# Attention over pairs of key tiles, staged token tiles and a later modulation in a hybrid encoder block

## The diff under test

The first modulation now covers only the 4,096 columns of sh1 and sc1, in slices of 2,048 columns and four buffers. The first two own tiles are loaded, normalised and transposed before it. The other 8,192 columns are made during mixer B's attention, in 256 parts of 512 columns with two buffers. Token tiles go through a class that runs each step (load, square, scale, transpose, modulate, project, rotate, transpose heads) for another tile in every turn, and a unit's first tiles are started before the attention of the unit before it. Mixer B's attention takes two key tiles a step: two score matmuls, one exponential over 1,024 columns, two and two matmuls; scores run one step ahead, and all halves share one bank for the denominator, which is copied out before the reciprocal. The conversions of expert weights come earlier within the same stages. In the expert stage the gate column is copied to a small tile of its own.

```diff
+    acc = V(BIG, [128, 4096], F32)
     t_acc = T("acc")
-    stg_t = [T("stg0"), T("stg1")]
+    stg = [V(BIG + 16384 + i * 8192, [128, 2048], F32) for i in range(4)]
+    stg_t = [T("stg%d" % i) for i in range(4)]
...
+    def mod_part(bufs, bufs_t, a, a_t, k, col0, n):
+        i = stg_i[0] % len(bufs)
         stg_i[0] += 1
+        st = bufs[i]
+        P.dma("sp", "dx", st, w_ada[k * 128:(k + 1) * 128, col0:col0 + n], writes=[bufs_t[i]])
         if k == 0:
+            P.op("dve", lambda e: e.tensor_scalar(out=a, in0=st, scalar1=c_act[:, 0:1], scalar2=None, op0=ALU.mult),
+                 reads=[bufs_t[i], t_cact], writes=[a_t])
         else:
+            P.op("dve", lambda e: e.scalar_tensor_tensor(out=a, in0=st, scalar=c_act[:, k:k + 1], in1=a, op0=ALU.mult,
+                                                         op1=ALU.add),
+                 reads=[bufs_t[i], t_cact], writes=[a_t])
+
+    def mod_sum(a, a_t, c0, n, bank):
+        pm = pbank(bank)
...
-    for k in range(16):
-        for pc in range(4):
-            mod_chunk(0, k, pc)
-    mod_finish(0)
...
+    def mod_first():
+        for k in range(16):
+            for pc in range(2):
+                mod_part(stg, stg_t, acc[:, pc * 2048:(pc + 1) * 2048], t_acc, k, pc * 2048, 2048)
+        mod_sum(acc, t_acc, 0, 32, 7)
...
+    def own_turned(j):
+        p = p_load(xr[1024 + j * 128:1024 + (j + 1) * 128, :], 128)
+        p_square(p)
+        p_norm(p)
+        p_turn(p)
+        own_p.append(p)
+    own_turned(0)
+    own_turned(1)
+    mod_first()
     for j in range(8):
-        produce(xr[1024 + j * 128:1024 + (j + 1) * 128, :], 128, hT_own[:, :, j * 128:(j + 1) * 128], hto_t[j])
-        mod_h2_step(8)
+        p_mod(own_p[j], hT_own[:, :, j * 128:(j + 1) * 128], hto_t[j])
+        if j + 2 < 8:
+            own_turned(j + 2)
...
+        st["pre"], st["mid_a"], st["mid_b"] = pre, (lambda: None), mid_b
+        return st
...
-    def run_pipeline(tiles):
-        n_ = len(tiles)
-
-        def a1(i_):
-            if 0 <= i_ < n_ and tiles[i_][0] is not None:
-                tiles[i_][0][0]()
-
-        def a2(i_):
-            if 0 <= i_ < n_ and tiles[i_][0] is not None:
-                tiles[i_][0][1]()
-        a1(0)
-        a1(1)
-        a2(0)
-        for i_ in range(n_):
-            a1(i_ + 2)
-            a2(i_ + 1)
-            tiles[i_][1]()
-            if i_ > 0:
-                tiles[i_ - 1][2]()
-        if n_:
-            tiles[n_ - 1][2]()
...
+    class Staged:
+        def __init__(self, tiles):
+            self.tiles = tiles
+            self.p = {}
+            self.st = {}
+            self.t = -5
+        def made(self, i, fn):
+            if 0 <= i < len(self.tiles) and self.tiles[i][0] is not None:
+                if fn is p_load:
+                    self.p[i] = p_load(self.tiles[i][0], self.tiles[i][1])
+                else:
+                    fn(self.p[i])
+        def step(self):
+            t, n_ = self.t, len(self.tiles)
+            self.t += 1
+            if 0 <= t - 1 < n_:
+                self.st[t - 1]["mid_a"]()
+            self.made(t + 3, p_norm)
+            self.made(t + 2, p_turn)
+            self.made(t + 5, p_load)
+            self.made(t + 1, p_mod)
+            if 0 <= t < n_:
+                self.st[t] = self.tiles[t][2](self.p[t]["h"] if t in self.p else None)
+            if 0 <= t - 1 < n_:
+                self.st[t - 1]["mid_b"]()
+            self.made(t + 4, p_square)
+            if 0 <= t < n_:
+                self.st[t]["pre"]()
+            if 0 <= t - 1 < n_:
+                self.tiles[t - 1][3](*self.st[t - 1]["kb"])
+        def head(self):
+            while self.t < 0:
+                self.step()
+        def run(self):
+            while self.t <= len(self.tiles):
+                self.step()
...
+        g["run"].run()
+        kaT, t_ka, t_va, vslot, kstride = g["kaT"], g["t_ka"], g["t_va"], g["vslot"], g["kstride"]
+        if un + 1 < len(units):
+            plans[un + 1]["run"].head()
...
-            cast_early(20 + (j + 1) * 13 // 32, [t_kb[j]])
+            cast_early(20 + min(13, (j + 1) * 13 // 23), [t_kb[j]])
...
+    late_stg = [V(206336 + i * 2048, [128, 512], F32) for i in range(2)]
+    late_acc = [V(206336 + 4096, [128, 512], F32), V(EPB + 2048, [128, 512], F32)]
...
+    def late_parts(upto, sums):
+        while late[0] < min(upto, 256) and late[0] // 16 < late[1] + 2:
+            cc, k = late[0] // 16, late[0] % 16
+            mod_part(late_stg, late_stg_t, late_acc[cc % 2], late_acc_t[cc % 2], k, 4096 + cc * 512, 512)
+            late[0] += 1
+        if sums and late[1] < late[0] // 16:
+            cc = late[1]
+            mod_sum(late_acc[cc % 2], late_acc_t[cc % 2], 32 + cc * 4, 4, 6)
+            late[1] += 1
...
-        steps = [(hh, half, t) for hh in range(4) for half in range(2) for t in range(32)]
+        steps = [(hh, half, t) for hh in range(4) for half in range(2) for t in range(0, 32, 2)]
 
         def issue_S(si):
             hh, half, t = steps[si]
-            sbk = (0, 1, 7)[si % 3]
-            pi = si % 4
-            P.op("pe", lambda e: e.matmul(pbank(sbk), lhsT=kbT[:, kvh, t * 128:(t + 1) * 128],
-                                          rhs=qbT[:, hh, half * 512:(half + 1) * 512], start=True, stop=True),
-                 reads=[t_kb[t]] + tq[half * 4:half * 4 + 4], writes=[PB[sbk]])
-            P.op("act", lambda e: e.activation(out=ptb[pi], in_=pbank(sbk), func=AF.Exp, scale=SCALE),
-                 reads=[PB[sbk]], writes=[ptb_t[pi]])
+            pi = si % 2
+            sb = (0, 4)[pi]
+
+            def f(e):
+                ins = None
+                for u in range(2):
+                    ins = e.matmul(pbank(sb + u), lhsT=kbT[:, kvh, (t + u) * 128:(t + u + 1) * 128],
+                                   rhs=qbT[:, hh, half * 512:(half + 1) * 512], start=True, stop=True)
+                return ins
+            P.op("pe", f, reads=[t_kb[t], t_kb[t + 1]] + tq[half * 4:half * 4 + 4], writes=[PB[sb], PB[sb + 1]])
+            P.op("act", lambda e: e.activation(out=ptb[pi], in_=pbanks(sb, 2), func=AF.Exp, scale=SCALE),
+                 reads=[PB[sb], PB[sb + 1]], writes=[ptb_t[pi]])
 
         def issue_PV(si):
             hh, half, t = steps[si]
-            pi = si % 4
-            sel = (hh * 2 + half) % 2
-            ob, zb = 2 + sel, 4 + sel
+            pi = si % 2
+            ob, zb = 2 + (hh * 2 + half) % 2, 7
 
             def g(e):
-                e.matmul(pbank(ob), lhsT=vB[:, t, kvh * 128:(kvh + 1) * 128], rhs=ptb[pi], start=(t == 0),
-                         stop=(t == 31))
-                return e.matmul(pbank(zb), lhsT=ones_bf, rhs=ptb[pi], start=(t == 0), stop=(t == 31))
-            P.op("pe", g, reads=[ptb_t[pi], t_vb[t], t_const], writes=[PB[ob], PB[zb]])
-            if t == 31:
+                ins = None
+                for u in range(2):
+                    e.matmul(pbank(ob), lhsT=vB[:, t + u, kvh * 128:(kvh + 1) * 128], rhs=ptb[pi][:, u * 512:(u + 1) * 512],
+                             start=(t + u == 0), stop=(t + u == 31))
+                for u in range(2):
+                    ins = e.matmul(pbank(zb), lhsT=ones_bf, rhs=ptb[pi][:, u * 512:(u + 1) * 512], start=(t + u == 0),
+                                   stop=(t + u == 31))
+                return ins
+            P.op("pe", g, reads=[ptb_t[pi], t_vb[t], t_vb[t + 1], t_const], writes=[PB[ob], PB[zb]])
+            if t == 30:
                 head = kvh * 4 + hh
-                P.op("dve", lambda e: e.reciprocal(out=epb, in_=pbank(zb)), reads=[PB[zb]], writes=[t_epb])
+                P.op("dve", lambda e: e.tensor_copy(out=epb, in_=pbank(zb)), reads=[PB[zb]], writes=[t_epb])
+                P.op("dve", lambda e: e.reciprocal(out=epb, in_=epb), reads=[t_epb], writes=[t_epb])
                 P.op("dve", lambda e: e.tensor_tensor(out=obT[:, head, half * 512:(half + 1) * 512], in0=pbank(ob),
                                                       in1=epb, op=ALU.mult),
                      reads=[PB[ob], t_epb], writes=[t_ob[head * 2 + half]])
         inter_ops = []
+        done = {}
+
+        def made(i_):
+            st = done[i_] = inter[i_][2](None)
+            st["pre"]()
+            st["mid_a"]()
+            st["mid_b"]()
+
+        def finished(i_):
+            inter[i_][3](*done[i_]["kb"])
+        for i_ in range(len(inter or ())):
+            inter_ops.append(lambda i_=i_: made(i_))
+            if i_ > 0:
+                inter_ops.append(lambda i_=i_: finished(i_ - 1))
         if inter:
-            n_ = len(inter)
-            for i_ in range(n_):
-                inter_ops.append(inter[i_][1])
-                if i_ > 0:
-                    inter_ops.append(inter[i_ - 1][2])
-            inter_ops.append(inter[n_ - 1][2])
+            inter_ops.append(lambda: finished(len(inter) - 1))
         issue_S(0)
-        issue_S(1)
         for si in range(len(steps)):
```

(125 more changed lines are left out.)

322 lines of the change are left out of this document (139 added, 183 removed).

## What the kernel has to compute

```python
mod = silu(c) @ w_ada + b_ada                  # 2048 -> 6 x 2048
sh1, sc1, gt1, sh2, sc2, gt2 = split(mod, 6)
h = rmsnorm(x, g_attn) * (1 + sc1) + sh1       # needs sh1, sc1 alone
proj = h @ w_in                                # q, k, v of both mixers, and gates
y_a = mixer_a(...) @ w_a_up    # windows (128,1), (512,4), (2048,16), 4 heads each
y_b = mixer_b(...) @ w_b_up    # 16 query heads, 4 key heads, all 4096 keys:
                               # softmax(q k^T * 128**-0.5) v, q and k normalised, rotated
merged = sigmoid(gate_a) * y_a + sigmoid(gate_b) * y_b
x = x + gt1 * (merged @ w_out)
h2 = rmsnorm(x, g_ffn) * (1 + sc2) + sh2       # needs the other four from here on
x = x + gt2 * moe(h2)                          # 64 experts, top 8, one shared
out = rmsnorm(x, g_final)
```

## Baseline

| what | value |
| --- | --- |
| time, median of 3 runs | 6872.4 us (6843.4 to 7095.5) |
| profiled execution: time and span | 6879.5 us, 6877.3 us |
| PE, DVE, ACT busy | 3962.4, 2186.1, 2115.5 us |
| moved by the DMA queues | 964.68 MB |
| ScalarE on one token tile: square, scale, copy of the transposed tile | 1.90, 2.00, 1.86 us |
| VectorE on one token tile: two operations | 2.29 us each at most |
| w_ada, 768 KB: from issue to landing | 4.8 us |
| exponential of 512 columns (L946) x1024 | 603.4 us, 597 ns each |
| first copy of a transposed own tile (L463) starts | 298.6 us |
| last value copy of mixer A (L735), first key rotation of mixer B (L601) | 1595.1 us, 1674.9 us |
| DMA share from 4128 to 5500 us | 0.95 |

### Its profile

One profiled execution on the slowest core, in us unless ns is written; L12 is line 12 of the kernel. 1 busy time (PEld: TensorE's weight loads), 2 busy tenths in 40 slices (PEclk: granted clock), 3 DMA queues, 4 the chain that ended last, 5 costly groups with the idle time before them and its releaser, 6 DMA issues.

```text
span 6877.3 us, 64218 instructions; the slowest of 8 cores (6774.1 to 6877.3 us)
## 1 busy us (share of the span) xinstructions
PE 3962.4 (58%) x19194; PEld 1888.4 (27%) x19194; DVE 2186.1 (32%) x3834; ACT 2115.5 (31%) x3327; POOL 484.0 (7%) x607
## 2 busy tenths in 40 slices
PE   0103766765763887897895654555444545436545
PEld 0102333332331333343442322222222222213221
DVE  3444444546553322321213442122212212212212
ACT  0012553544561777784111211111111112112111
POOL 0000000000000000001110000001011101101113
PEclk9999877877886999998997776777776777767766
DMA  7653466465753244246755279899899997999987
GB/s 198 193 180 130 100 118 107 101 131 109 128 122 61 56 78 89 54 87 88 69 51 108 57 154 198 177 178 198 171 187 206 191 190 166 187 195 197 190 169 241
DMA packets 357433, 964.68 MB, mean 140 GB/s; under 512 B 139568, under 2 KB 187696, under 8 KB 336560
## 3 DMA queue, kind: packets, MB, share of 16 engines
q0 software_dynamic: 285232, 692.81, 56.8%
q1 hardware_dynamic: 71552, 263.97, 11.7%
HBM read 1372.53 MB, written 192.73 MB: 228 GB/s over the span
## 4 chain that ended last, share of the span: by engine, by line
DMA 35%; PE 34%; DVE 10%; issue 10%; ACT 7%; PEldq 3%; DVEq 1%; POOLq 0%; POOL 0%; ACTq 0%; PEld 0%; SPq 0%; another core or an unknown queue 0%
DMA idle<-e_bias 22%; PE psum L508 9%; DMA arena<-w_ada 4%; PE psum L1496 4%; PE psum L1467 3%; DMA arena<-w_in 3%; PE psum L956 3%; PE psum L958 3%; PE psum L1048 3%; PE psum L943 3%; PEldq L170 3%; DVE arena L465 2%; DMA arena<-yrows,arena 2%; ACT arena L463 2%; DVE arena L394 2%
## 5 line engine op out<-in xcount | busy, mean ns | idle before, releaser
L508 PE MATMUL psum<-arena 128*128 128x512 bf16 (+1 forms) x3648 | 925.7, 417 | 334.8 <-DVE arena L581 101.9
L1496 PE MATMUL psum<-arena 128*128 128x512 bf16 x1456 | 459.7, 486 | 530.7 <-DVE arena L1485 530.7
L1467 PE MATMUL psum<-arena 128*128 128x512 bf16 x2912 | 647.9, 382 | 12.0 <-ACT arena L1451 10.4
L946 ACT ACTIVATE arena<-psum 128x512 bf16<-128x512 f32 x1024 | 603.4, 597 | 102.3 <-PE psum L943 56.6
L508 PEld LDWEIGHTS psum<-arena 128*128 128x128 bf16 (+1 forms) x3648 | 383.4, 107 | 831.9 <-issue 500.1
L1448 PE MATMUL psum<-arena 128*128 128x128 bf16 x1456 | 169.7, 308 | 698.1 <-issue 545.6
L1471 ACT ACT_TABLE_LOAD x88 | 112.9, 1283 | 1271.7 <-PE psum L1467 1271.7
L956 PE MATMUL psum<-arena 128*128 128x512 bf16 x1024 | 405.1, 396 | 100.0 <-ACT arena L946 99.8
L443 ACT ACTIVATE arena<-arena 128x2048 bf16<-128x2048 f32 x102 | 194.1, 1903 | 727.6 <-DMA arena<-xr 504.7
L958 PE MATMUL psum<-arena 128*128 128x512 bf16 x1024 | 403.9, 394 | 0.0
L943 PE MATMUL psum<-arena 128*128 128x512 bf16 x1024 | 402.7, 395 | 0.0
(11 more groups left out here) (182 smaller groups left out, 4983.0 us busy)
## 6 DMA issues: line engine op xcount, KB each, us to landing
arena<-w POOLq DMA_DIRECT2D x129, 2048.0 KB, 36.5
wcast<-w POOLq DMA_DIRECT2D x63, 2048.0 KB, 13.5
arena<-wcast POOLq DMA_DIRECT2D x63, 2048.0 KB, 40.9
arena<-w_ada SPq DMA_DIRECT2D x128, 768.0 KB, 4.8
arena<-xr SPq DMA_DIRECT2D x78, 1024.0 KB, 6.1
yrows<-arena SPq DMA_DIRECT2D x91, 512.0 KB, 10.9
arena<-w_in POOLq DMA_DIRECT2D x15, 2048.0 KB, 45.9
arena<-w_in POOLq DMA_DIRECT2D x32, 512.0 KB, 7.1
```

The lines of the kernel that those rows point to most:

```text
L508: ins = e.matmul(po[0:n, :], lhsT=hT_ap[:, k, 0:n], rhs=wv[:, k, :], start=(k == 0), stop=(k == 15))
L946: P.op("act", lambda e: e.activation(out=ptb[pi], in_=pbank(sbk), func=AF.Exp, scale=SCALE), reads=[PB[sbk]], writes=[ptb_t[pi]])
L1467: ins = e.matmul(pbank(bank), lhsT=xgT[g][:, k, :], rhs=wv_[:, k, :], start=(k == 0), stop=(k == 15))
L1496: ins = e.matmul(pbank(b2), lhsT=hidT[h][:, fc, :], rhs=wv_[:, fc, cs], start=(fc == 0), stop=(fc == 3))
```

## Forecast, written ahead of the run

Three stretches stand before an expert stage with DMA engines over 90% busy, left unchanged. 6872 - 350 (front) - 200 - 40 (staging) = 6280 us, shaded to 6270 us; 8 in 10 between 6120 and 6430 us.

## Timing with the edit

Change in run time: -6.5%.

The changed kernel took 6417.3 us (median of 4 runs, 6405.7 to 6610.2). Against the kernel before on the same chips the ratio is 0.9352, 95% interval 0.9295 to 0.9409; ratios leave out runs in which the cores of one die had a lower clock than the others. That is 6.5% faster, about 445 us of 6872 us; 600 us had been forecast.

A forecast was written before the change was run, and what follows sets the result against it.

The forecast's parts named there:

- Front: Modulation and own tiles before the first projection: shorter first part ends near 225 us, first projection near 280 us, saving 350 us.
- Staging: Token tiles of mixer A and mixer B's keys and first queries: steps a tile ahead save 200 plus 40 us of waits.
- Attention: Mixer B's attention: TensorE already nearly full without query tiles, small modulation parts against it; zero change, 60 us either way.
- Behind the attention: Output projections, routing and 64 experts: hardly touched, DMA engines over 90% busy in the experts; 3,700 us left alone.

## Looking back

### Why the direction was right and the size was not

**What made the kernel faster.** The first projection starts at 239 us instead of 620 us on the same core, 382 us of the 439 us by which that core got faster. Two causes of like size make it up. With the whole modulation computed in front, but in slices of 1,024 KB with four buffers and the own tiles pipelined, the first projection came at 431 us: 190 us from the faster front. Moving 8,192 of the 12,288 columns into the attention brought the other 192 us, and cost 108 us there. That run's whole time was 0.9481 of the kernel before, the changed kernel's 0.9352, so the move nets about 90 us.

**Front, forecast 350 us, measured 382 us.** Right in size, wrong in part of its reason, so the closeness is partly luck. I took the w_ada transfers to be at their pace and scaled the bytes by two thirds, for an end near 225 us; six own tiles were to add 55 us. The new first part's last operation started at 171.5 us (in the run without late parts), and the tiles then took 67 us. The transfers had not been at the pace of the DMA engines: while nearly all that came in was w_ada, the kernel before moved 238 GB/s at a DMA share of 0.88, each of its two buffers of 768 KB in turns of 7.7 us, 4.6 us for the transfer and 1.8 us for the operation; with four buffers of 1,024 KB the kernel after moved 297 GB/s at the full share. Number and size of the buffers weren't taken apart.

**Staging, forecast 240 us, measured 123 us.** I took back 200 of the 284 us that TensorE waited for token tiles, and 40 us in the first query tiles. The key, value and first query tiles of mixer B gained 110 us. Mixer A gained 13 us on core 5, 32 us in the mean of the cores. I counted waits as if each could be taken away; some moved. TensorE's waits of 101 us (reciprocal) and 60 us (modulated rows) in front of projections left the top of the list, the one for the scaled rows only fell from 117 to 103 us, but the next unit's tiles now start before a unit's banded attention, and its wait for VectorE's masked exponentials rose from 34 to 110 us. That the early starts cause this is read from the order of the work and wasn't tried by itself.

**Attention, forecast no change, measured +206 us on that core, 930 to 936 us before and 1,094 to 1,140 us after on all. This is the step that failed.** I named both harms, the small parts that each wait for a transfer in VectorE's queue and the one denominator bank, and yet took zero with 60 us either way; nothing stood against them, as ScalarE wasn't the limit and the longer exponential had nothing to give. I didn't price the shorter lead of the scores at all. The four corners, median of eight cores:

| attention stage | no late parts | late parts |
| --- | --- | --- |
| single tiles, two denominator banks | 931 us (before) | 1,076 us |
| pairs, one bank | 1,006 us | 1,111 us (the change) |

So late parts cost 105 to 145 us, pairs 35 to 75 us, together 180 us. VectorE takes 0.75 us for 512 columns, where 1,536 take 1.82 us, and each part waits for its own transfer: 363 us in this stage. Not that idle time itself hurts, but what stands behind it in VectorE's queue: TensorE waited 114 us for the copy of the shared denominator bank. With two banks it waited 126 us for the modulation's last part ahead of its sums instead. With six buffers VectorE's wait fell to 76 us and the stage by 38 us. Of the other 67 us TensorE's busy time at a lower clock takes some 23 us and a longer wait for the projection weights w_in some 30 us (on core 5). The clock went down with the waits: in the stretch without query tiles it was granted at 0.99, then 0.88, a mix of 1.2 and 2.4 GHz, with TensorE busy 74% rather than 97% of it. Without the late parts it was 1.00 there. The Trainium skill, "DMA: Bandwidth & Descriptors", section "Rules for kernel authors", asks to issue a DMA early and to wait for it late. The six-buffer run agrees, by the 38 us.

The pairs' share is seen with the late parts away. In the same stretch a key tile took 0.71 us against 0.66 us: scores ran two steps ahead and then one, and from a pair's scores to its values 1.92 us passed, while TensorE had 1.72 us of matmuls to fill them. The 0.05 us over 1,024 key tiles are some 50 us; the copy of the one denominator bank made TensorE wait another 36 us.

**Behind the attention, forecast no change, measured -140 us on that core, -128 us in the mean of all.** I had left this stage alone since the DMA engines were over 90% busy. But TensorE waited 505 us there for a VectorE copy, which waited for a dummy transfer of a branch not taken, because the gate column was read from that branch's buffer. The page of the kernel before said so: its chain of work that ended last gives that transfer (idle<-e_bias) 22% of the span. With the column read in place again the wait was back (530 us) and the chain gave it 24%; the part behind the attention took some 35 us more in the mean of the cores on one chip. The whole took 0.9432 instead of 0.9352 of the time before, with intervals that overlap. So this small line is worth about 35 us, since 243 us of waits for weights came up behind it. Another 45 us lie before the experts, from the last exponential to the first expert matmul: 877 us before, 832 us after, 832 to 841 us in the six variants. On core 5 TensorE had stood 41 us at once for the first weights of mixer A's up-projection (w_a_up), and 1.6 us after. GpSimd issues them behind the conversions of expert weights, the last of which went out at 3142 us, just after the last exponential (3141 us), and after the change at 2734 us, 109 us before it (2843 us). So I put this part down to the conversions' earlier place; no run put them back. What is left, some 45 us in the experts, stays open, and its size isn't firm: from the first expert matmul to the end the kernel before took 2,806 us, and the same code after it took 2,723, 2,739 and 2,749 us in three profiles, 2,824 us in two on the chip of the run with the column in place, where the kernel before was about 90 us slower as well.

**The sum.** Forecast -350 - 240 + 0 + 0 = -590 us; measured on core 5 -382 - 123 + 206 - 140 = -439 us. Two terms that I set to zero were the second and third largest, and for the most part cancelled each other. That 6417 us still lie below the 6430 us at the top of my range is luck: without the gain behind the attention it would have been about 6,550 us, an estimate from the 128 us of the mean.

### What to carry to other kernels

Work put into an engine's idle time isn't free if each piece waits for its own transfer: look at what stands behind it in that queue, and let the transfers run several pieces ahead. Even then the added traffic can turn up as a wait for something else, as it seems to have done here for w_in. Before a slow stream of loads is moved off the path, see whether it runs at the rate the DMA engines can give: here more and larger buffers, with the own tiles pipelined, brought as much as moving two thirds of it. A longer instruction on an engine that wasn't the limit brought nothing here, and it used up the lead of the engine that was; add up the latency from a score matmul to the matmul that uses it, and compare it with the work that is queued in between. Before a stage is left alone, look for it in the chain that ended last: a line that is no work at all stood at its top.

### What the runs showed of the hardware

VectorE's multiply-add in f32 takes 752 ns for 512 columns, 1,819 ns for 1,536 and 2,352 ns for 2,048, so small slices pay about 0.22 us each beside 1.04 ns a column. The exponential takes 597 ns for 512 and 1,024 ns for 1,024 columns, 0.17 us and 0.83 ns a column. While nearly all that came in was w_ada, with all eight cores doing the same, core 5 moved 238 GB/s with two buffers of 768 KB and 297 GB/s with four of 1,024 KB; with the own tiles' work between, 191 and 289 GB/s.
